# Routing of a mixture of experts: token lists by products of place and block matrices, and expert choice for seven of nine tiles inside the merge

### Which function is being tuned?

```python
def hier_moe(x, w_rg, b_rg, w_re, b_re, w1, w3, w2):
    ...
    lg = (xf @ w_rg + b_rg).astype(jnp.float32)
    g = jnp.argmax(lg, axis=-1)
    g_gate = jnp.take_along_axis(jax.nn.softmax(lg, axis=-1), g[:, None], axis=-1)
    le = (xf @ w_re + b_re).astype(jnp.float32).reshape(n, N_GROUPS, EXPERTS_PER_GROUP)
    le_g = jnp.take_along_axis(le, g[:, None, None], axis=1)[:, 0]
    top_v, top_i = lax.top_k(le_g, TOP_K)
    gates = g_gate * jax.nn.softmax(top_v, axis=-1)
    eidx = g[:, None].astype(jnp.int32) * EXPERTS_PER_GROUP + top_i.astype(jnp.int32)
    return grouped_experts(xf, eidx, gates, w1, w3, w2).reshape(B, T, D).astype(x.dtype)
```

### What was edited?

The choice of the experts is cut in three parts: tiles 0 to 3 are chosen on VectorE at step 6 of the merge loop, tiles 4 to 6 at step 8, and tiles 7 and 8 in the routing block. Ranks follow by part, with products on TensorE at steps 8 and 9. For each assignment VectorE writes a row of 128 with the token number at its place in the block, and a one-hot row of 48 for its block; 18 accumulated products of the two give the lists, so the scatters, the list in DRAM and its transpose are gone. A product with a triangular matrix takes the place of the five doubling steps over the experts' block counts. ScalarE casts the first expert's weights in the routing block and no longer in the experts' block.

```diff
+PART = 4
+PARTS = (slice(0, 4), slice(4, 7), slice(7, 9))
...
+    def first(self, onehot, values, best, weight, weights, scratch):
+
+        n, m = values.shape[1], values.shape[2]
+        self.chain.link(self.dve.reduce_max(best, values, axis=X))
+        self.tt(onehot, values, best.unsqueeze(2).to_broadcast([P, n, m]), ALU.is_equal)
+        self.tt(scratch, onehot, weights.unsqueeze(1).to_broadcast([P, n, m]), ALU.mult)
+        self.chain.link(self.dve.reduce_max(weight, scratch, axis=X))
+        self.tt(onehot, scratch, weight.unsqueeze(2).to_broadcast([P, n, m]), ALU.is_equal)
+
+    def experts(self, p, chosen):
+        t = PARTS[p]
+        k, dve, chain, best = self.k, self.dve, self.chain, self.best
+        n, i0 = t.stop - t.start, t.start
+        t4, le, u32 = self.t4[:, 0:n], self.le[:, 0:n], self.u32[:, 0:n]
+        one1, one2, both = self.one[:, 0, t], self.one[:, 1, t], self.both[:, t]
+        group = self.lg[:, t, 0:NGROUPS]
+        self.first(t4, group, best[:, 0, t], best[:, 1, t], routing(k, "first4"), u32[:, :, 0:NGROUPS])
+        dve.tensor_tensor(self.t32[:, t], group, best[:, 0, t].unsqueeze(2).to_broadcast([P, n, NGROUPS]), ALU.subtract)
+        grouped = le.rearrange("p t (g e) -> p t g e", g=NGROUPS)
+        src = self.lg[:, t, NGROUPS:NR].rearrange("p t (g e) -> p t g e", g=NGROUPS)
+        self.tt(grouped, src, t4.unsqueeze(3).to_broadcast([P, n, NGROUPS, PER_GROUP]), ALU.mult)
+        chain.link(dve.tensor_scalar(t4, t4, 1.0, -NEG, ALU.subtract, ALU.mult))
+        self.tt(grouped, grouped, t4.unsqueeze(3).to_broadcast([P, n, NGROUPS, PER_GROUP]), ALU.add)
+        self.first(one1, le, best[:, 1, t], self.e_of[:, 0, t], routing(k, "first32"), u32)
+        chain.link(dve.scalar_tensor_tensor(out=le, in0=one1, scalar=3 * NEG, in1=le, op0=ALU.mult, op1=ALU.add))
+        self.first(one2, le, best[:, 2, t], self.e_of[:, 1, t], routing(k, "first32"), u32)
+        dve.tensor_tensor(best[:, 3, t], best[:, 2, t], best[:, 1, t], ALU.subtract)
+        chain.link(dve.tensor_scalar(self.e_of[:, :, t], self.e_of[:, :, t], -1.0, float(EXPERTS), ALU.mult, ALU.add))
+        self.tt(both, one1, one2, ALU.add)
+        if i0 == 0:
+            chain.link(dve.tensor_scalar(self.both[:, 0, :], self.both[:, 0, :], routing(k, "valid"), None, ALU.mult))
+            chain.link(dve.memset(self.prefix[:, 0, :], 0.0))
+        else:
+            dve.wait_ge(chosen, p)
+        for i in range(i0, t.stop - 1):
+            self.tt(self.prefix[:, i + 1, :], self.prefix[:, i, :], self.both[:, i, :], ALU.add)
+        i = t.stop - 1
+        dve.tensor_tensor(self.prefix[:, i + 1, :], self.prefix[:, i, :], self.both[:, i, :], ALU.add).then_inc(chosen, 1)
+
+    def places(self, t, ranks):
+        k, dve, chain = self.k, self.dve, self.chain
+        n = t.stop - t.start
+        ranks = ranks[:, EXPERTS * t.start:EXPERTS * t.stop].rearrange("p (t e) -> p t e", t=n).unsqueeze(1).to_broadcast([P, 2, n, EXPERTS])
+        rank, over, ci = self.rank[:, :, t], self.over[:, :, t], self.ci[:, :, t]
+        self.tt(self.mine[:, :, t], self.one[:, :, t], ranks, ALU.mult)
+        chain.link(dve.reduce_sum(rank, self.mine[:, :, t], axis=X))
+        chain.link(dve.tensor_copy(ci, rank))
+        chain.link(dve.tensor_single_scalar(ci, ci, 7, ALU.arith_shift_right))
+        chain.link(dve.tensor_copy(over, ci))
+        spot = self.shift[:, :, t]
+        chain.link(dve.scalar_tensor_tensor(out=spot, in0=over, scalar=-float(BLOCK), in1=rank, op0=ALU.mult, op1=ALU.add))
+        for i in range(t.start, t.stop):
+            for j in range(2):
+                dve.tensor_scalar(self.hot[:, j, i, :], routing(k, "places"), self.shift[:, j, i:i + 1], routing(k, "token")[:, i:i + 1],
+                                  ALU.is_equal, ALU.mult)
...
+                def ranks(p):
+                    t = PARTS[p]
+                    out = k.ps[:, RANK[p], E * t.start:E * t.stop]
+                    pe.wait_ge(s_choice, 16)
+                    pe.wait_ge(q_both, p + 1)
+                    pe.matmul(out, routing(k, "before_"), both[:, t].rearrange("p t e -> p (t e)"), start=True, stop=False)
+                    pe.matmul(out, routing(k, "ones_"), prefix[:, t].rearrange("p t e -> p (t e)"), start=False, stop=True).then_inc(q_rank, 1)
+
                 turn_heads(0)
                 turn_heads(1)
                 for i in range(TILES + 1):
+                    if i == TILES - 1:
+                        ranks(0)
                     if i < TILES:
                         project_out(i, 0)
+                    if i == TILES:
+                        ranks(1)
...
+                def choose(p):
+                    dve.wait_ge(s_choice, 16)
+                    dve.wait_ge(s_lg, 1 + PARTS[p].stop)
+                    choosing.experts(p, q_both)
+
+                def place(p):
+                    dve.wait_ge(q_rank, p + 1)
+                    choosing.places(PARTS[p], k.ps[:, RANK[p], :])
+
                 def low_weights(*parts):
                     for kk in parts:
                         dve.wait_ge(s_wh, kk + 1)
@@ -1981,157 +2103,99 @@
                         logits(i - 2)
                     if i + 2 < TILES:
                         low(i + 2)
+                    if i == TILES - 3:
+                        choose(0)
+                    if i == TILES - 1:
+                        choose(1)
+                        place(0)
+                place(1)
                 logits(TILES - 1)
+                k.chosen = choosing.chain.n
...
+                choosing.experts(2, q_both)
                 dve.wait_ge(q_cnt, 1)
-                chain.link(dve.tensor_scalar(e32[:, 1, :], k.ps[:, 1, 0:EXPERTS], float(BLOCK), 1.0, ALU.max, ALU.subtract))
-                chain.link(dve.tensor_copy(ei[:], e32[:, 1, :]))
+                chain.link(dve.tensor_scalar(ext[:], k.ps[0:E, COUNT, 0:P], float(BLOCK), 1.0, ALU.max, ALU.subtract))
+                chain.link(dve.tensor_copy(ei[:], ext[:]))
                 chain.link(dve.tensor_single_scalar(ei[:], ei[:], 7, ALU.arith_shift_right))
-                chain.link(dve.tensor_copy(e32[:, 2, :], ei[:]))
-                chain.link(dve.tensor_copy(e32[:, 3, :], e32[:, 2, :]))
-                a, b = 3, 4
-                for d in (1, 2, 4, 8, 16):
-                    chain.link(dve.tensor_copy(e32[:, b, 0:d], e32[:, a, 0:d]))
-                    tt(e32[:, b, d:], e32[:, a, d:], e32[:, a, 0:EXPERTS - d], ALU.add)
-                    a, b = b, a
-                tt(e32[:, 5, :], e32[:, a, :], e32[:, 2, :], ALU.subtract)
-                chain.link(dve.tensor_copy(k.spare_n[:], e32[0:1, a, EXPERTS - 1:EXPERTS]))
-                ends = e32[0:1, a, :].unsqueeze(1).to_broadcast([1, SPARE, EXPERTS])
-                chain.link(dve.tensor_tensor(spare_f[:], ends, const(k, "iota16", 1).unsqueeze(2).to_broadcast([1, SPARE, EXPERTS]), ALU.is_le))
-                chain.link(dve.reduce_sum(e32[0:1, 1, 0:SPARE], spare_f[:], axis=X))
-                chain.link(dve.tensor_scalar(e32[0:1, 1, 0:SPARE], e32[0:1, 1, 0:SPARE], float(EXPERTS - 1), None, ALU.min))
-                chain.link(dve.tensor_copy(k.spare_of[:], e32[0:1, 1, 0:SPARE]))
-
-                dve.wait_ge(q_rank, 1)
-                ranks = k.ps[:, 0, 0:T * EXPERTS].rearrange("p (t e) -> p t e", t=T)
-                for j, one in enumerate((one1, one2)):
-                    tt(u32[:], one[:], ranks, ALU.mult)
-                    chain.link(dve.reduce_sum(c[:, 5, :], u32[:], axis=X))
-                    chain.link(dve.tensor_copy(ci[:], c[:, 5, :]))
-                    chain.link(dve.tensor_single_scalar(ci[:], ci[:], 7, ALU.arith_shift_right))
-                    chain.link(dve.tensor_copy(c[:, 6, :], ci[:]))
-                    chain.link(dve.tensor_scalar(c[:, 7, :], c[:, 6, :], 0.0, None, ALU.is_gt))
-                    tt(u32[:], one[:], const(k, "iota32").unsqueeze(1).to_broadcast([P, T, EXPERTS]), ALU.mult)
-                    chain.link(dve.reduce_sum(c[:, 8, :], u32[:], axis=X))
-                    tt(u32[:], one[:], e32[:, 5, :].unsqueeze(1).to_broadcast([P, T, EXPERTS]), ALU.mult)
-                    chain.link(dve.reduce_sum(c[:, 9, :], u32[:], axis=X))
-                    chain.link(dve.tensor_scalar(c[:, 9, :], c[:, 9, :], float(EXPERTS - 1), None, ALU.add))
-                    tt(c[:, 9, :], c[:, 9, :], c[:, 6, :], ALU.add)
-                    tt(c[:, 9, :], c[:, 9, :], c[:, 8, :], ALU.subtract)
-                    tt(c[:, 9, :], c[:, 9, :], c[:, 7, :], ALU.mult)
-                    tt(c[:, 9, :], c[:, 9, :], c[:, 8, :], ALU.add)
-                    tt(c[:, 9, :], c[:, 9, :], c[:, 6, :], ALU.subtract)
-                    chain.link(dve.scalar_tensor_tensor(out=c[:, 10, :], in0=c[:, 9, :], scalar=float(BLOCK), in1=c[:, 5, :], op0=ALU.mult, op1=ALU.add))
-                    dve.tensor_copy(k.slots[:, j, :], c[:, 10, :]).then_inc(q_sl, 1)
-
```

(178 more changed lines are left out.)

### Where does the old version spend its time?

One profiled execution on the slowest core, in us unless ns is written; L12 is line 12 of the kernel. 1 busy time (PEld: TensorE's weight loads), 2 busy tenths in 40 slices (PEclk: granted clock), 3 DMA queues, 4 the chain that ended last, 5 costly groups with the idle time before them and its releaser, 6 DMA issues. The chain is left out here.

```text
span 1952.2 us, 37190 instructions
## 1 busy us (share of the span) xinstructions
PE 1633.7 (84%) x15031; PEld 1271.2 (65%) x15031; DVE 1284.1 (66%) x1692; ACT 853.6 (44%) x1357; POOL 402.5 (21%) x371
## 2 busy tenths in 40 slices
PE   5879899998478888688889499429999999999990
PEld 3747676786257777456667288417888888888870
DVE  6446442153668787679784554538888888988964
ACT  5331302222022322243434454127877877877850
POOL 0012122100213334233332000041022122222204
PEclk9979999999569999799999699659999999999995
DMA  9539699704858999999999423038999999999957
GB/s 334 183 122 355 230 351 364 253 28 145 332 195 345 384 370 421 365 331 384 364 359 375 140 100 151 22 152 323 397 401 407 409 400 405 404 403 405 402 210 277
DMA packets 109167, 585.71 MB, mean 300 GB/s; under 512 B 15248, under 2 KB 20752, under 8 KB 56048
## 3 DMA queue, kind: packets, MB, share of 16 engines
q0 software_dynamic: 47184, 304.44, 40.9%
q1 hardware_dynamic: 61856, 279.40, 36.6%
HBM read 537.80 MB, written 46.01 MB: 299 GB/s over the span
## 5 line engine op out<-in xcount | busy, mean ns | idle before, releaser
L2222 DVE TENSOR_TENSOR e_l<-first_w,e_h 128x1024 fp32r<-128x1024 f32 x256 | 294.9, 1218 | 10.4 <-ACT e_h L2219 10.1
L2219 ACT CAST e_h<-first_w 128x1024 fp32r<-128x1024 f32 x256 | 250.2, 1048 | 83.1 <-POOLq L2292 42.7
L375 DVE STREAM_TRANSPOSE d_ring<-d_ring 128x2048 f32<-128x2048 f32 x96 | 219.8, 2299 | 16.8 <-DMA d_ring<-in_cache_k,rows 16.3
L2181 PE MATMUL ps<-e_h,e_xh 128*128 128x512 f32 x512 | 207.2, 405 | 3.1 <-DVE e_xl L2231 3.1
L2183 PE MATMUL ps<-e_h,e_xl 128*128 128x512 f32 x512 | 204.2, 399 | 0.0
L2182 PE MATMUL ps<-e_l,e_xh 128*128 128x512 f32 x512 | 204.1, 399 | 0.0
L250 PE MATMUL ps<-d_ring,d_qb 128*32 128x128 f32 x3072 | 118.1, 303 | 87.8 <-DVE d_ring L375 87.4
L632 PE MATMUL ps<-wh,xh 128*128 128x512 f32 (+1 forms) x432 | 183.5, 425 | 6.2 <-DVE wl L867 6.2
L634 PE MATMUL ps<-wh,xl 128*128 128x512 f32 (+1 forms) x432 | 174.5, 404 | 0.0
L633 PE MATMUL ps<-wl,xh 128*128 128x512 f32 (+1 forms) x432 | 174.4, 404 | 0.0
L2299 POOL COPY e_row<-order 128x1 uint32 x32 | 80.7, 2523 | 424.2 <-PE ps L2189 418.1
(11 more groups left out here) (347 smaller groups left out, 3045.0 us busy)
## 6 DMA issues: line engine op xcount, KB each, us to landing
e_w<-in_w_down SPq DMA_DIRECT2D x32, 2048.0 KB, 8.8
first_w<-in_w_up SPq DMA_DIRECT2D x62, 1024.0 KB, 7.7
first_w<-in_w_gate SPq DMA_DIRECT2D x62, 1024.0 KB, 10.6
cat<-in_w_in SPq DMA_DIRECT2D x8, 2048.0 KB, 12.9
ys_d<-e_y SPq DMA_DIRECT2D x32, 512.0 KB, 10.0
ys_d<-cat POOLq DMA_DIRECT2D x1, 8192.0 KB, 32.5
kT<-in_x_prompt SPq DMA_DIRECT2D x8, 512.0 KB, 8.1
m_stage<-in_w_out SPq DMA_DIRECT2D x4, 1024.0 KB, 5.0
```

What stands on the lines that cost most here:

```text
L375: dve.transpose(self.in_ring((KEYS, b, g)), self.in_ring((KEYS, b, g))).then_inc(self.s_kt, 1)
L2181: pe.matmul(out, high, w_high, start=first, stop=False)
L2219: return act.copy(h13[:, :, kk, :], w13[:, :, kk, :])
L2222: return dve.tensor_tensor(l13[:, :, kk, :], w13[:, :, kk, :], h13[:, :, kk, :].bitcast(F32), ALU.subtract)
```

### What were the times without the change?

| what | before |
|---|---|
| median of three runs | 1953.54 us |
| the profiled execution | 1954.16 us |
| its span | 1952.2 us |
| TensorE, VectorE, ScalarE busy | 84%, 66%, 44% |
| GpSimd busy | 21% |
| 1200 to 1210 us: TensorE busy, granted clock | 10.00 us, 1.00 |
| 1250 to 1290 us: DMA share, by tens | 0.00, 0.00, 0.02, 0.02 |
| 1400 to 1900 us: TensorE, VectorE busy, DMA share | 496.59 us, 434.23 us, 0.96 |

### Faster or slower?

Change in run time: -1.4%.

The changed kernel takes 1928.3 us in the median of four runs (1920.18 to 1930.57), the kernel before 1953.55 us (1949.8 to 1960.62, four runs). The ratio is 0.9863, 95% interval 0.9839 to 0.9887: faster by 1.4%, 25.3 us between the medians. The profiled execution took 1930.57 us, its span is 1928.7 us, 23.5 us under the span before.

A forecast was written before the change was run, and what follows sets the result against it. The prediction took the routing block, where one engine at a time works, to count whole in the span: 31 us gained, 9 given back in the merge, 0.5 from early casts, written as 22, so 1931 us, range 1922 to 1942.

The forecast's parts named there:

- the routing block's loss reaches the end: Routing block: falls from 49.4 to 18.5 us, giving 31 us, whole in the span since the experts start only behind it.
- The prices from small operations: Routing block: about 26 small chained VectorE operations of 0.2 to 0.3 us choose for two tiles, 5.7 us.
- the choice in the merge holds TensorE: Merge, tile 6: choosing four tiles, 7.2 us, before the residual add makes TensorE wait 6 us; 9 us back in all.
- the second piece: Merge, before tile 8's add: the second piece of VectorE work, 9.7 us, nearly fits the 9.37 us idle there.
- The way to slower that was feared: Merge: TensorE's clock stays at 1.2 GHz from 1213 us to its end, 22 us more: 1965 us; slower 0.02.
- Half a microsecond for the early cast: Experts' start: first expert's casts, made during routing, give about 1 us more; 0.5 us stands in the sum.
- the sum: Whole kernel: 31 us from the routing block, less 9 given back, plus 0.5, written as 22 us: 1931 us.

### Why was the prediction right, and where its steps were off?

**The main cause.** Before, the token lists went through DRAM: GpSimd issued 18 scatters one after another, 1.26 us apart, then the list was reloaded and turned. VectorE worked beside the first 5.4 us of it and then waited 20.27 us, with TensorE and ScalarE idle. The change makes the lists with 18 small products that end under VectorE's other work. With all tiles chosen in the routing block and the rest of the change kept, the block took 29.4 us, about VectorE's work in it before (28.9 us) without the wait; merge and routing (from tile 5's transposes to the first load of the experts' block) took 77.56 us where they took 97.27, 19.7 us less; and the kernel took 1931.05 us against 1953.96. The whole change took 22.4 us out of merge and routing, and the kernel took 1928.3 us.

**That the routing block's loss reaches the end.** Forecast: the block falls from 49.4 to 18.5 us, and all of it counts, as the experts start behind it. Measured: 18.1 us, and the first load of the experts' block came 21.64 us earlier in the profile. The first rounds of the experts gave 1.3 us of that back; 0.6 us of it goes with the early cast, and what makes the other 0.7 us is open. The prices from small operations of the trace before (0.17 to 0.46 us) held: an operation on 64 columns took 0.22 us.

**That the choice in the merge holds TensorE.** Forecast: the choice for four tiles, 7.2 us, stands right ahead of tile 6's residual add, and costs 6 us of wait, 2 us of low clock and 0.7 us of rank products; 9 us in all. Measured: the choice took 7.37 us, TensorE waited 6.05 us, and the merge grew by 8.6 us. Its terms, from the same starts in both timelines: 6.22 us up to tile 6's transposes, 2.44 us from them to the logits (granted clock 0.72 of 2.4 GHz from 1220 to 1230 us, where transposes took 1.97 us for 1.05, and products were started 0.43 us apart for 0.23), 0.45 for rank products, 0.25 for the second piece, less 0.76 at tile 8, where the last transposes and what follows them ran faster than before. The way to slower that was feared, the clock held at 1.2 GHz to the end of the merge, did not come: the granted clock was 1.00 from 1230 to 1240 us. With that choice one step later, in VectorE's idle time, TensorE waited for nothing there, its granted clock stayed at 1.00, merge and routing took 8.66 us less, and the kernel took 1922.66 us. The cause of the 8.6 us is shown. These rows show a clock that is low behind the wait, at 1.2 GHz, and full again while TensorE works on: products start 0.43 us apart up to 1225.28 us and 0.23 us apart behind 1225.69. The Trainium skill has the same order of events (TensorE: Matmul & The Clock Gate, "What's actually happening": an idle array is gated to half its clock, and activity releases it).

**What the choice in the merge brings in all.** The prediction never priced the parts against each other. VectorE does some 20.6 us of choosing and placing in the merge, but against the kernel that chooses all tiles in the block, the block shrinks by 11.3 us only (29.4 to 18.1 us), and the merge grows by 8.6: 2.7 us are left. The work itself grew when it was cut in three. An operation on all nine tiles (288 columns) took 0.46 us; on four, three and two tiles it took 0.29, 0.26 and 0.22 us, 0.77 us in sum. From 64 to 288 columns is 0.24 us, 1.07 ns a column, so by this estimate some 0.15 us of each operation does not depend on its size. The Trainium skill has the same shape of cost (Perfetto Trace Analysis, "Optimizing Scalar/DVE Operations": a fixed access overhead in each instruction, about 60 ns for SBUF, with a profiled latency of about twice that); the 0.15 us of this trace are a little more than twice 60 ns.

**Half a microsecond for the early cast: wrong.** The prediction let ScalarE's casts, made during routing, bring the experts forward by about 1 us and put 0.5 us into its sum, which so comes to 22.5 us (31 less 9 plus 0.5) and was written as 22. Measured: nothing. VectorE's subtractions did start 1.05 us earlier, but the first product waits for the gathered rows, and those came later: GpSimd's copy of the row list, 0.18 us when it starts ahead of VectorE's run of subtractions, took 0.61 us behind its start, and the gather was in flight 7.39 us (1276.69 to 1284.08) against 7.07 (1276.79 to 1283.86). With the casts put back, and with them the tile that they write, the rows came 0.82 us sooner after the block's first load. The 0.43 us of the copy stand in all three kernels with the early cast and in none of the three without; the gather's 0.32 us do not, as it was in flight 7.07 us in one kernel with the cast too. The Trainium skill names a mechanism that would make this copy wait (SBUF — State Buffer, "SBUF: two separate sides": a VectorE operation with two inputs from SBUF and a GpSimd operation that reads SBUF lock each other out of a shared pair of ports). The rows agree with it: in the middle of the rounds the same copy ran from 1447.47 to 1451.19 us, 3.72 us, while VectorE subtracted without a break until 1451.14.

**What the sum left out.** 22 us were forecast, from the stages that the diff touches; merge and routing gave 22.4. The median moved by 25.3 us, to 1928.3 us, inside the 1922 to 1942 us that were forecast. A gain that the sum did not have is a side effect of the early cast: to outlive the routing block, the tile of the experts' high parts was moved to the right side of the on-chip memory, with all tiles behind it shifted. Moved so in the kernel before and nothing else changed, the kernel took 1944.48 us for 1953.96 (ratio 0.9958, interval 0.994 to 0.9976); the round fell from 18.165 to 17.995 us, 4.9 us in 29 rounds, and the rest of these 9.5 us is not explained. Put back in the changed kernel, together with the cast, the round was 18.165 us again and the time 1933.41 us, 5.1 us more. In the change itself the 29 rounds took 6.0 us less: 4.9 us by their pace, and 1.1 us because one round of the kernel before was 1.3 us longer than the others, as single rounds are, by 1.1 us, in kernels with the new lists and without them. The last stage took 3.2 us more in the profiled execution after the change, but it varies by as much among kernels with the same instructions there.

So 1931 us was near for a good reason in its large terms, and the distance of 3 us is a sum of things that were not forecast and partly cancel. It is not right in every step: a gain of half a microsecond was claimed that is not there, and one of about 5 us was not seen.

### What carries over to other kernels?

A list that is built by scatters of one number in each partition is paid by the instruction, 1.26 us apiece on one queue, and then by a trip to DRAM and back. Here 18 accumulated products of one-hot rows took 4.4 us of TensorE in its place, all of it under other work. The one-hot rows themselves took 4.7 us of VectorE, but with the slot arithmetic that went, VectorE's work in the block stayed about the same (29.4 us for 28.9). Before work is moved into another stage, find the engine's next consumer there: the same 7.4 us of VectorE cost 8.6 us with what follows them, ahead of an operation that TensorE waits for, and nothing one step later, in an idle stretch of 7.8 us. Count again when work is cut in pieces: where an operation takes 0.22 us on two tiles and 0.46 us on nine, moving seven ninths of the data moves only half of the time.

### What did the runs show of the hardware?

In these kernels the pace of back-to-back products went with where their operands lie. With one tile of 32 KB in each partition on the left side of the on-chip memory, and the tiles after it moved by as much, a triple of products with 512 columns took 0.700 us; with it on the right side 0.687 us, in two programs and in four. These are the 48 products of a round that read this tile of the experts' high parts or the tile of their low parts, which moved up into its place (11.28 us on the left, 11.11 to 11.13 us on the right). The 24 other products of the round, on tiles that were shifted with it, take 5.68 to 5.69 us in all six. Nothing waits in either, and the copies and subtractions beside them take the same time (VectorE's 1.22 and 1.22 us, ScalarE's 1.05 and 1.05 us). The Trainium skill counts TensorE among the users of SBUF that wait for no other engine (SBUF — State Buffer, "SBUF: two separate sides"); these runs do not tell whether the slower pace is a wait on someone or a matter of the addresses by themselves, nor which of the moved tiles makes it. That was not tried.
